# Fewer clearing turns on the idle cores and earlier gates on the context core of a hybrid trunk step

## The edit

The idle cores clear the four buffers 70 times instead of 85. On the context core the loop over the 16 convolution tiles is written out by tile: the gates of the four chunks of `u` stand ahead of tiles 0, 3, 6 and 9 instead of 0, 4, 8 and 12, and the gates of the first three chunks of `z` ahead of tiles 11, 13 and 14 instead of 14, 15 and behind 15. On the latent cores the order stays as it was.

```diff
--- before.py
+++ after.py
@@ -71,7 +71,7 @@
 REP = 32
 SIDES = 3
 
-IDLE_FILLS = 85
+IDLE_FILLS = 70
 
 
 def vector_end(q):
@@ -1165,12 +1165,16 @@
                     dve.tensor_tensor(four, four, biased, ALU.add)
                     dve.drain().then_inc(conv_done, 1)
 
-            for j in range(4):
-                glu(j)
-                for i in range(4):
-                    conv_tile(4 * j + i)
-                    if j == 3 and i:
-                        silu_gate(C_CZ + i - 1, 8 + i - 1, z_gate[:, (i - 1) * N:i * N])
+
+            u_after, z_after = ((0, 3, 6, 9), (11, 13, 14)) if kd.ctx else ((0, 4, 8, 12), (14, 15, 16))
+            for f in range(KT + 1):
+                if f in u_after:
+                    glu(u_after.index(f))
+                if f in z_after:
+                    i = z_after.index(f)
+                    silu_gate(C_CZ + i, 8 + i, z_gate[:, i * N:(i + 1) * N])
+                if f < KT:
+                    conv_tile(f)
 
             def over_tiles(bank, n):
 
```

## The computation

```python
def conv_mixer(h, w_in, dw, dw_b, ln_g, ln_b, w_out):
    a, g, z = jnp.split(h @ w_in, 3, axis=-1)
    u = a * jax.nn.sigmoid(g)
    u = lax.conv_general_dilated(u, dw[:, None, :], window_strides=(1,),
                                 padding=[(CONV_K // 2, CONV_K // 2)],
                                 dimension_numbers=('NWC', 'WIO', 'NWC'),
                                 feature_group_count=CONV_WIDTH) + dw_b
    y = jax.nn.silu(layer_norm(u, ln_g, ln_b)) * jax.nn.silu(z)
    return y @ w_out

# for each layer: h = rms_norm(x, norm_g) * (1 + scale) + shift, x = x + gate * mixer(h); at the end rms_norm(x, final_g)
```

## The kernel as it stood

| | us |
|---|---|
| median of 3 runs | 752.55 (752.38 to 752.58) |
| the profiled execution, its own time | 752.54 |
| its span on the slowest core | 751.0 |
| core 0 (context): span, and mean clock 0.927 | 711.1 |
| cores 2, 4, 6 (latent): spans, clocks 0.967, 0.967, 0.974 | 717.0, 716.1, 717.4 |
| cores 1, 3, 5, 7 (idle): spans | 750.9, 751.0, 750.7, 751.0 |
| TensorE busy with matmuls on core 0 / core 6 | 596.4 / 649.8 |
| VectorE busy on core 0 / core 6 / an idle core | 385.1 / 355.1 / 585.2 |

### Profiler output for the unedited kernel

The page is one execution under the profiler, slowest core; times in us unless marked ns, Lnnn a source line. Parts: engine busy times, 40 slices in busy tenths (PEclk is TensorE's granted clock), DMA queues, the critical chain, the costliest instruction groups (busy, mean ns, idle before and its releaser), DMA issues.

```text
span 751.0 us, 228 instructions; the slowest of 8 cores (711.1 to 751.0 us)
## 1 busy us (share of the span) xinstructions
DVE 585.2 (78%) x85; POOL 0.2 (0%) x4
## 2 busy tenths in 40 slices
DVE  6777888877887877888887788887788887788884
POOL 0000000000000000000000000000000000000000
DMA  0000000000000000000000000000000000000000
GB/s 7 0 0 0 0 0 0 0 0 0 0 0 0 0 0 0 0 0 0 0 0 0 0 0 0 0 0 0 0 0 0 0 0 0 0 0 0 0 0 2
DMA packets 18, 0.18 MB, mean 0 GB/s; under 512 B 0, under 2 KB 0, under 8 KB 0
## 3 DMA queue, kind: packets, MB, share of 16 engines
HBM read 0.00 MB, written 0.00 MB: 0 GB/s over the span
## 4 chain that ended last, share of the span: by engine, by line
DVEq 98%; issue 1%
DVEq L1260 97%; DVEq L1256 0%; DVEq L1257 0%
## 5 line engine op out<-in xcount | busy, mean ns | idle before, releaser
L1259 DVE MEMSET w_raw<- 128x8192 f32 x85 | 585.2, 6885 | 156.9 <-issue 156.9
L1383 POOL MEMSET const-bfloat16-1.0<- 128x1 bf16 x1 | 0.1, 101 | 0.0
L1383 POOL MEMSET const-uint8-127<- 128x1 uint8 x1 | 0.1, 101 | 0.0
L1383 POOL MEMSET const-float32-0.0<- 128x1 f32 x1 | 0.1, 98 | 0.2 <-issue 0.2
L1383 POOL MEMSET const-float32-1.0<- 128x1 f32 x1 | 0.1, 98 | 0.0
```

Source lines behind the costliest of these rows:

```text
L1259: dve.memset(raw[:, 0:4], 0.0)
L1383: nc = _bacc.Bacc("TRN2", target_bir_lowering=False, num_devices=1, dynamic_dma_scratch_size=64)
```

## Forecast, written ahead of the run

The prediction took the idle cores' clearing loop as the bound, then the slowest latent core: 717.4 us plus 1.5 us outside the span gives 718.9 us. It forecast 718.7 us, 80% range 714 to 724 us.

## Measured

Faster: a run takes 4.4% less time than it did.

The changed kernel takes 719.37 us (median, 717.29 to 720.49) where the kernel before took 752.57 us beside it: ratio 0.9555, 95% interval 0.9533 to 0.9578. In some executions, whatever the kernel, the cores of one die show a lower clock and a longer span; ratios leave these out, and without any turns all executions looked so, which is why that kernel has no ratio.

The account below looks back on a forecast made before the run.

Parts of the forecast that it names:

- The idle cores' new end: Idle cores' clearing loop: 15 turns fewer at 8.73 us each, 131 us less, so they end near 620 us.
- Who is last then: Computing cores: the end passes to the slowest latent core, core 6, its program untouched, at 717.4 us.
- The term outside: Time of the profiled execution outside the span: 752.54 us against 751.0, so 1.5 us added to 717.4.
- The context core's gain: Core 0, new gate order: 9.5 us of VectorE waits go, last gate near 531 us, end near 699 us.
- The way to the other side: Computing cores' clock falls once idle VectorEs are silent from 620 us, end at 762 us; slower given 0.02.
- the ground under it: Idle cores: they move no data to speak of and wait for no other core; no size given.

## Afterwards

### Why the time fell as forecast, and which steps were off

**Main cause.** In the kernel before, the time was that of four idle cores clearing a buffer: 85 turns of 8.73 us, ending at 751 us, while the slowest computing core ended at 717.4 us. 70 turns end at 619 us, so the end passed to the slowest latent core, at 715.5 to 718.7 us over four executions. With the cut of the turns alone the kernel took 719.1 us, ratio 0.9556 (0.9540 to 0.9572); with the new order of gates alone it took 752.7 us, ratio 1.000 (0.9990 to 1.0009). The whole gain is the turns.

**The idle cores' new end: right.** The forecast took (585.2 + 156.9) / 85 = 8.73 us a turn and 15 turns less, an end near 620 us; they ended at 618.3 to 620.8 us, with the same 6885 ns a clear.

**Who is last then: right.** It named the slowest latent core, unchanged at 717.4 us, plus what lies outside the span. The latent cores came at 712.6 to 718.7 us over four executions. The term outside was taken from the kernel before, 752.54 - 751.0 = 1.5 us; in the changed one it was 717.29 - 715.5 = 1.8 us. That is 0.3 us in 719.

**The context core's gain: right in kind, 2 us too large.** The forecast was a last gate near 531 us, the mean of the convolution near 597 instead of 609.8 us and an end near 699 us. (It placed the old mean 42 us behind the last gate; by the trace it was 44.9 us behind the gate at 564.9, and 41.9 us behind the start of the 96 matmuls ahead of it.) The gate came at 530.9 and the mean at 597.3 us, but the core ended at 701.2 us. The chain that ended last on core 0 before the change, at the mean (start, us, engine, line):

```profile
567.85 41.93 PE acc L461 x96
609.77 3.57 PE side L632 x32
```

The same place in the chain after the change:

```profile
596.53 0.69 DVE conv_t L1165
597.31 6.43 PE side L632 x32
```

The stretches of core 0 after the change around it (us of the stretch, busy us of TensorE, its weight loads, VectorE, ScalarE and GpSimd, then clock, DMA share, GB/s):

```profile
560.00:580.00 20.00, 14.99 (x35) 6.27 (x33) 19.30 (x8) 2.08 (x3) 0.00 (x0) 0.97 0.89 303
580.00:600.00 20.00, 2.69 (x12) 2.69 (x13) 16.93 (x5) 0.00 (x0) 0.00 (x0) 0.50 0.00 1
600.00:610.00 10.00, 10.00 (x58) 5.85 (x60) 2.29 (x1) 1.91 (x1) 0.00 (x0) 0.86 0.19 52
```

TensorE used to arrive at the mean straight from 96 matmuls. Now it has done them before the last tiles are convolved and stands idle: 2.69 us of matmuls in the 20 us from 580, at a granted clock of 0.50, the lower of its two levels, 1.2 GHz. So the 32 matmuls of the mean took 6.43 instead of 3.57 us, and of 12.5 us gained at that point 9.9 were left at the end. By the Trainium skill's page "TensorE: Matmul & The Clock Gate" (The HAM clock gate) an idle TensorE falls back to 1.2 GHz and is released by activity; the trace agrees, with 0.50 before and 0.86 in the ten us after. The missed step was to move the mean earlier without asking how TensorE spent the time in front of it. It cost nothing, since core 0 was not last.

**The way to the other side: a real danger, named by the wrong mechanism.** The forecast's worst case was that the computing cores' clock falls once the idle VectorEs are silent. With 70 turns it does not: the slowest latent core had 0.94 from 660 us on, where the one before had 0.95. But the ground under it, that a core which waits for nobody and moves no data is of no concern to the others, is false. With no turns at all the kernel took 821.9 us, with 35 turns 779.7 us (ratio 1.0321, 1.0249 to 1.0393), with 55 turns 744.8 us (0.9900, 0.9863 to 0.9937). What falls is the rate of the others' weight loads, from 354 and 419 to 218 and 213 GB/s in two stretches of a latent core with 35 turns. Late loads begin 50 to 65 us behind the end of the idle programs: with 55 turns a load of that core took 4.9 us to land up to 540 us, then 12.4, 21.8 and 28.9 us in the three stretches of 20 us that follow, against 4.8 to 4.9 us with 70 turns. The lower clock comes after them: with 35 turns loads were late from 370 us, TensorE idled more between 380 and 400 us at a clock of 1.00, and the clock fell to 0.89 in the next 20 us. In the changed kernel 619 us plus 50 to 65 us is 669 to 684 us, and from 680 us on that core moves 45 GB/s or less. The gain is whole because 70 turns reach far enough, not because the idle cores don't matter. The forecast had no reason for that; in this part its number came by luck. On the number of cells written it does not depend: with one partition cleared instead of 128 it took 718.8 us.

**What stays open.** Why loads slow after the idle programs end is not settled. The traces show a part of how: with 35 turns there are stretches in which the DMA share of a latent core is 0.06, one engine of 16, at 18 GB/s, while a load of the chain that ended last has not landed. What holds that one engine back is not seen. What the end of a program sets off, on the chip or outside the kernel, and what a running one keeps away, look alike here; and whether VectorE has to be at work or the program only has to last was not tried. By the Trainium skill's page "HBM Reference" (Specifications (TRN2)) two cores of a pair share an HBM domain and a core that streams alone gets more than its half, about 425 GB/s. The trace agrees with the rate, 417 to 422 GB/s with an idle neighbour, and the page of an idle core shows 0.15 to 0.18 MB in all. So no traffic that the profile shows on the idle cores is the cause; what they or others move behind the end of their programs, it doesn't show. Which core is hit, and when, is open too: core 2 most with 35 and 55 turns, cores 0, 4 and 6 with none. Core 2 was last in nine of the ten executions with 35 and 55 turns, so it is not chance from one execution to the next; but all ten ran on one chip, and the kernel with none ran on another.

### What to carry to other kernels

On several cores, look at the spans of all of them before any engine: if cores without work end last, their filling is the bound, and a tuned stage elsewhere gives nothing until it is shortened. Do not delete such a filler on that ground: shorten it in steps, and place its end where the computing cores' heavy loads are nearly over. Size it anew whenever the computing cores change, as here 15 turns fewer than 70 cost some 24 us and 15 more cost 33 us. Nor does it have to be as short as here: once it ends before the computing cores, less of it gains nothing. By the turns of 8.73 us and the 8.9 us outside them, 80 turns would end near 707 us, still ahead of the latent cores, with more room on the side where loads suffer; this is an estimate and was not run.

### What the hardware did that had not been expected

- The computing cores' loads suffer once the programs of the idle cores have ended. With these ended at 14 us, a latent core read 265 GB/s where it read 362, and its ScalarE waited 181.5 us for weights against 76.0 us. It is not steady: from 540 to 580 us of the same execution that core read 422 and 420 GB/s again.
- Loads that came late ended on a single DMA engine of 16: with 35 turns the DMA share in two such stretches was 0.06 and 0.08, at 18 and 19 GB/s.
- The effect is late: the first cores hit had slow loads 50 to 65 us after the idle programs had ended (from 370 us with the end at 314, from 540 with 489, from 60 to 80 with 14), others more than 100 us after. The eight buffers of the weight ring can hide it for a while: with 55 turns TensorE first waited for a load at 601.6 us, 112 us after that end.
- A clear of 8192 columns of f32 takes 6885 ns with one partition as with 128.
